# Casting the gated tile's high part on ScalarE, with its low part behind the next weight chunk's low part

**Trace summary.** One profiled execution on the slowest core, in us unless ns is written; L12 is line 12 of the kernel. 1 busy time (PEld: TensorE's weight loads), 2 busy tenths in 40 slices (PEclk: granted clock), 3 DMA queues, 4 the chain that ended last, 5 costly groups with the idle time before them and its releaser, 6 DMA issues.

```text
span 2107.5 us, 33925 instructions
## 1 busy us (share of the span) xinstructions
PE 2009.1 (95%) x14347; PEld 1722.8 (82%) x14347; DVE 1505.1 (71%) x1978; ACT 742.7 (35%) x1075; POOL 250.0 (12%) x286
## 2 busy tenths in 40 slices
PE   8999988887999999999999999999999999989998
PEld 7888985554887888887698878888898998868998
DVE  6887553334789899946679889997973884666564
ACT  6554421111412121244642122123352652464343
POOL 1000002321111111400121011131000004011000
PEclk9999999999999999999999999999999999999999
DMA  9656769999665765532026576562323434315674
GB/s 282 214 170 206 249 256 390 413 408 404 201 187 178 217 197 177 182 109 77 21 82 208 166 223 206 184 188 74 108 82 109 121 99 132 124 48 159 179 195 123
DMA packets 384132, 387.30 MB, mean 184 GB/s; under 512 B 18041, under 2 KB 351342, under 8 KB 371566
## 3 DMA queue, kind: packets, MB, share of 16 engines
q1 hardware_dynamic: 355438, 304.31, 44.8%
q0 software_dynamic: 27952, 79.77, 11.3%
q10 hardware_dynamic: 592, 1.05, 0.1%
HBM read 430.68 MB, written 1.05 MB: 205 GB/s over the span
## 4 chain that ended last, share of the span: by engine, by line
PE 74%; DVE 14%; DMA 8%; ACT 2%; issue 1%; POOL 1%; SPq 0%; DVEq 0%; POOLq 0%; ACTq 0%
PE B L2382 21%; PE B L2383 21%; PE B L2384 21%; DMA WB<-in_w 5%; PE B L2842 2%; DVE MACC L1070 2%; DVE R L993 2%; DMA MADW<-in_ada_w 1%; PE B L3274 1%; DVE HF L1376 1%; DVE LO L982 1%; PE B L2877 1%; PE B L3248 1%; PE B L3259 1%; DMA W<-in_w 1%
## 5 line engine op out<-in xcount | busy, mean ns | idle before, releaser
L1070 DVE SCALAR_TENSOR_TENSOR MACC<-MADW,CS,MACC 128x1024 f32<-128x1024 f32 x224 | 288.9, 1331 | 11.9 <-DMA MADW<-in_ada_w 7.4
L2382 PE MATMUL B<-hH,HI 128*128 128x512 f32 x720 | 282.0, 392 | 2.9 <-DVE LO L982 2.9
L2384 PE MATMUL B<-hH,LO 128*128 128x512 f32 x720 | 280.3, 389 | 0.0
L2383 PE MATMUL B<-hL,HI 128*128 128x512 f32 x720 | 280.1, 389 | 0.0
L1854 ACT ACTIVATE HI<-RAW 128x2048 fp32r<-128x2048 f32 (+3 forms) x95 | 149.0, 1569 | 188.6 <-PE B L2384 153.7
L982 DVE TENSOR_TENSOR LO<-RAW,HI 128x2048 fp32r<-128x2048 f32 (+3 forms) x95 | 176.2, 1855 | 27.8 <-ACT HI L1854 25.6
L2152 ACT ACTIVATE T<-B 128x512 f32<-128x512 f32 (+1 forms) x71 | 37.8, 532 | 431.5 <-PE B L2384 431.4
L2382 PE MATMUL B<-aH,HI 128*128 128x512 f32 x462 | 180.6, 391 | 2.9 <-DVE LO L982 2.9
L2383 PE MATMUL B<-aL,HI 128*128 128x512 f32 x462 | 179.8, 389 | 0.0
L2384 PE MATMUL B<-aH,LO 128*128 128x512 f32 x462 | 179.8, 389 | 0.0
L2382 PEld LDWEIGHTS B<-hH,HI 128*128 128x128 f32 x720 | 135.1, 188 | 31.5 <-DVE LO L982 3.2
(11 more groups left out here) (612 smaller groups left out, 5593.7 us busy)
## 6 DMA issues: line engine op xcount, KB each, us to landing
MADW<-in_ada_w POOLq DMA_DIRECT2D x128, 512.0 KB, 3.9
RAW<-in_ffn_w_gu SPq DMA_DIRECT2D x86, 512.0 KB, 5.3
W<-in_w SPq DMA_DIRECT2D x31, 1024.0 KB, 10.6
WB<-in_w SPq DMA_DIRECT2D x28, 1024.0 KB, 11.7
WA<-in_w SPq DMA_DIRECT2D x17, 1024.0 KB, 10.3
RAW1R<-in_ffn_w_gu SPq DMA_DIRECT2D x30, 512.0 KB, 5.1
RAW<-in_ffn_w_down SPq DMA_DIRECT2D x36, 384.0 KB, 3.6
RAW2R<-in_ffn_w_gu SPq DMA_DIRECT2D x26, 512.0 KB, 5.1
```

The costliest lines, as they stand in the source:

```text
L1070: ins = V.scalar_tensor_tensor(MACC[:, v, :], MADW[n % 2][:], c, MACC[:, v, :], ALU.mult, ALU.add)
L2382: mm(o, wh, xh, start=first, stop=False, **more)
L2383: mm(o, wh, xl, start=False, stop=False, **more)
L2384: return mm(o, wl, xh, start=False, stop=last, **more)
```

**Starting point.**

| what | value |
|---|---|
| median of 3 runs | 2109.01 us (2107.37 to 2114.9) |
| profiled execution, its own time | 2109.25 us |
| its span in the profile | 2107.5 us |
| PE busy | 2009.1 us (95%) |
| PEld busy | 1722.8 us (82%) |
| DVE busy | 1505.1 us (71%) |
| ACT busy | 742.7 us (35%) |
| POOL busy | 250.0 us (12%) |
| mean granted TensorE clock | 0.987 |
| chain that ended last | PE 74%, DVE 14%, DMA 8%, ACT 2% |

**Reference program.**

```python
def swiglu(h, w_gu, w_down):
    g, u = jnp.split(h @ w_gu, 2, axis=-1)
    return (jax.nn.silu(g) * u) @ w_down
...
        x = x + 0.5 * mx[2][:, None] * swiglu(modulate(rms_norm(x), mx[0], mx[1]), ffn1_w_gu[layer], ffn1_w_down[layer])
        ctx = ctx + 0.5 * mc[2][:, None] * swiglu(modulate(rms_norm(ctx), mc[0], mc[1]), ffn1_w_gu[layer], ffn1_w_down[layer])
```

**Modification.** In the chunks that are computed in the ordinary way, the cast into aH moves from VectorE to ScalarE, behind the Silu of the same chunk, and waits there for VectorE's product. The subtraction into aL stays on VectorE, but moves behind the low part of the next weight chunk; that of the last chunk of a half follows the loop.

```diff
@@ -1591,6 +1591,12 @@
                 if f == 0:
                     ve.wait_ge(E["cs_ready"], 2)
                     V.tensor_reduce(PICK[:], mat(IDENT).rearrange("p (q c) -> p c q", c=CT_W), AX, ALU.add)
+                def low_hidden(j):
+
+                    got("hid_high")
+                    V.tensor_tensor(aL[:, j, :n], T[2 + j % 2][:, :n], aH[:, j, :n].bitcast(F32), ALU.subtract)\
+                        .then_inc(E["hid_ready"], 1)
+
                 for half in range(2):
                     seven = f == SEVEN_F
                     normal = SEVEN_FROM[half] if seven else FT_HALF
@@ -1601,6 +1607,8 @@
                             low_quarters(weight_sums(half, normal))
                         elif j > 0 or half > 0:
                             prep(FFN_CHUNKS[j + 1])
+                        if j > 0:
+                            low_hidden(j - 1)
                         if planned(f, TURN_AT, half, j) is not None:
                             mod_read(planned(f, TURN_AT, half, j))
                         for n_unit in unit_list(f, half, j):
@@ -1609,8 +1617,9 @@
                         products()
                         got("silu_ready")
                         V.tensor_tensor(up[:, :n], B[2 * (j % 2) + 1][:, :n], gate[:, :n], ALU.mult).then_inc(E["gated"], 1)
-                        got("gated")
-                        split(aH[:, j, :n], aL[:, j, :n], up[:, :n], "hid_ready")
+                        t.next("gated")
+                    if normal:
+                        low_hidden(normal - 1)
                     if seven:
                         if half == 0:
                             blend(4)
@@ -2150,6 +2159,8 @@
                         act.wait_ge(E["gated"], t.at("gated", min(1, t.n["gated"] - 1)))
                         t.next("gated")
                         A.activation(T[j % 2][:, :n], B[2 * (j % 2)][:, :n], ACT.Silu).then_inc(E["silu_ready"], 1)
+                        act.wait_ge(E["gated"], t.at("gated"))
+                        A.activation(aH[:, j, :n], T[2 + j % 2][:, :n], ACT.Copy).then_inc(E["hid_high"], 1)
                         last_use = t.use()
                         if seven and 1 <= j < 4:
                             blend(j - 1)
```

**After the run.** Change in run time: +2.7%.

The changed kernel takes 2166.31 us (median; 2162.41 to 2169.55) against 2108.19 us of the kernel before in the same sessions: 58 us more, a ratio of 1.0269 with a 95% interval of 1.0247 to 1.0291. The profiled execution's span is 2167.8 us (2107.5 before).

What follows compares the result with a forecast made beforehand. It took TensorE to bound blocks 0 and 1, with VectorE nearly full; 8 and 14 us per block, together 44, plus perhaps 3 in the last block, raise 2109 us to 2156, range 2128 to 2180.

Steps and rivals of the forecast that it cites:

- What bounds the stage: Gate-and-up chunks of blocks 0 and 1: TensorE sets the time, VectorE nearly as full (92.57 of 103 us, 111.27 of 118).
- The chain: Blocks 0 and 1: product, tile cast, weight cast, then low part take 3.3 us, were 1.80; VectorE's round grows 2.1 us.
- Hand-overs between the engines: Between VectorE's product, ScalarE's two casts and the next low part: 0.2 us in all, part of the 3.3 us.
- The saving: Gate-and-up chunks: moving the cast into aH to ScalarE takes 0.43 us per chunk off VectorE.
- The sum: Blocks 0 and 1: 21 and 23 us needed per half, 11 and 16 missing after slack, counted as 8 and 14; together 44.
- the lead of the prepared chunks: Gate-and-up halves: a weight chunk's low part may come about 5 us late before TensorE waits, mostly paid back later.
- The idle time of the second half: Second half of the first block's gate-and-up chunks: 6.7 us of VectorE slack against the longer rounds.
- The chunk's time: Gate-and-up chunks of the first two blocks: a chunk takes 10.88 us, as 118 us hold 11.
- The down projections: Where the down projection begins, the delay taken up by weight chunks' lateness of about 5 us is mostly paid back.
- Block 3: Last block, TensorE 58.46 of 62 us, VectorE 41.47: it has the slack and gives perhaps 3 us.
- The way to the other side: Lead and VectorE's idle time swallow the chain, TensorE never waits, time stays at 2109 us; within 0.5% had chance 0.09.

**Why the prediction was right in its mechanism, and where its sizes were off.**

The main cause of the 58 us is the order of ScalarE's queue. The changed kernel puts the cast of the gated tile, which waits for VectorE's product, ahead of the cast of the next weight chunk, which before had started right behind the Silu. The kernel with that order took 2166.31 us. With that order alone reversed, it took 2111.67 us against 2108.86 before (ratio 1.0009, interval 0.9999 to 1.002), with the cast still on ScalarE and the low part still in its new place. The forecast of 2156 us had this mechanism and was 10 us short.

- *What bounds the stage.* The prediction said that TensorE sets the time in the gate-and-up chunks of blocks 0 and 1, with VectorE nearly as full. Both held, and that is why the wait tells: after the change VectorE's product starts without waiting for TensorE, and VectorE's round (10.97 us with four modulation sums) is the pace.
- *The chain.* Forecast was 3.3 us from the product's start to the next low part, and 2.1 us more per round. Measured: 3.18 us, and about 1.9 us (10.97 against 10.88 less 1.83 of waiting). From the start of each step to the start of the next, the product takes 0.71 us, the tile's cast 0.54 and the weight cast 1.93. Hand-overs between the engines, put at 0.2 us without a row, show as 0.03 us each. The tile's cast itself shows as 0.63 us, but the next instruction starts 0.54 us after it. With a second cast of the same size in the chain, a round grew by 0.52 us and the kernel took 2189.5 us, 23 more.
- *The saving.* The 0.43 us that VectorE no longer spends per chunk gain nothing: with ScalarE's order reversed, when the saving is there and the chain is not, the time is that of before. VectorE then just waits longer for TensorE (2.77 and 2.41 us in two rounds in a row; 2.18 and 1.83 before).
- *The sum, the step that was mis-sized.* The prediction counted 10 and 11 longer rounds in the two halves of a block (21 and 23 us), took off VectorE's idle time (10.4 and 6.7 us), and took off another 3 and 2 us for the lead of the prepared chunks: 8 and 14 us per block. The traces have 10 such rounds in each half, and in the last of them VectorE waits 1.44 us for ScalarE in place of 2.51, so some 18 us were added per half (an estimate: nine times 1.9 and once 0.9). What could take them in was the time that VectorE's products had waited for TensorE, behind the first product of a half: 8.7 and 2.7 us in block 0, 9.1 and 1.8 in block 1. After the change none of these products waits. The estimate leaves 9 and 15 us, then 9 and 16; measured are 9.4 and 15.6 us in block 0, 9.1 and 15.5 in block 1. So too much was added, too much was taken off for idle time, and the lead gave nothing that can be seen at the last product. These errors partly cancelled, which is luck. The two blocks' gate-and-up chunks cost 49.6 us, not 44.
- *The idle time of the second half.* Of the 6.7 us only 2.7 were waits for TensorE in block 0. Another 2.0 were waits for a DMA, and the rest were short gaps between instructions.
- *The chunk's time.* The 10.88 us are right as the distance of two products (616.53 and 627.41 us), but they do not follow from 118 us that hold 11 chunks, which gives 10.73. The sum does not use them.
- *The down projections.* Nothing was added for them. They brought another 4.3 and 2.4 us in block 0, -0.4 and 2.3 in block 1. Those of block 0's first half carry sums as well (VectorE was busy for 66.57 of 73 us there before), which leaves little room to make a delay good; no run isolates this.
- *Block 3.* 3 us were counted; it is 60.18 us late at its first product and 60.00 at its last. Before, VectorE had waited 2.03 us for TensorE in nearly every round there; after the change that wait is gone and the round is still 5.44 us, so the slack took in the whole chain. It was only just enough: with the second cast the round became 5.58 us. 3 us came instead between the first product of block 2 and that of block 3, and which step brought them was not looked into by a run. That the number counted for block 3 comes back there is chance.
- *The way to the other side.* Idle time and lead did not swallow the chain: of some 18 us added per half they took about 9 in the first halves and 2 to 3 in the second.

The tile's low part shows how causes combine. Moved behind the weight's low part, with the cast left on VectorE, the kernel took 2106.68 us: no cost. With the cast moved and the low part left directly behind it, 2139.1 us. Both together, 2166.31 us: the tile's low part could have filled the wait, and behind it, it comes on top.

The page "PSUM — Partial Sum Buffer" of the Trainium skill, section "Engine vs sequencer instructions", says that the queues of ScalarE, VectorE and GpSimd are strict FIFO. By that rule a weight cast behind a waiting tile cast has to wait too, and the trace agrees: ScalarE stood 8.06 us until the product ended, and the weight cast started 0.54 us behind the tile's cast.

**What to carry to other kernels.**

Before moving an operation to an idle engine, look at what stands behind it in that engine's queue: an operation that waits for a late result delays all the early work behind it. Put work that runs ahead (weight casts) in front, and what waits for the current tile behind it. On an engine that is nine tenths busy, count the new idle time per round against its slack. Here 0.43 us less work per round was worth nothing, as TensorE set the pace, and 2.5 us of idle time in each round cost most of the 58 us. Take as slack only the waits that the change can fill: in the second halves, where 6.7 us stood idle, it was 2 to 3 us.

**What the runs showed of the hardware that was not expected.**

TensorE's busy time rose by 28 us (2009.1 to 2037.2) with the same 14347 matmuls. The timeline of TensorE in the changed kernel shows where most of it arises, behind a wait for a low part:

```profile
608.24 0.79 PE L2393 MATMUL B<-hH,HI 128*128 128x512 f32 x1 [3.48 <-DVE LO L982]
608.83 0.63 PE L2394 MATMUL B<-hL,HI 128*128 128x512 f32 x1
...
610.96 0.63 PE L2393 MATMUL B<-hH,HI 128*128 128x512 f32 x1
611.39 0.47 PE L2394 MATMUL B<-hL,HI 128*128 128x512 f32 x1
611.69 0.39 PE L2395 MATMUL B<-hH,LO 128*128 128x512 f32 x1
611.92 0.39 PE L2393 MATMUL B<-hH,HI 128*128 128x512 f32 x1
```

The windows of the same stretch (granted clock in the column behind POOL):

```profile
608.24:611.40 3.16, 3.16 (x8) 2.48 (x9) 3.06 (x4) 0.00 (x0) 0.53 (x1) 0.50 0.43 105
611.40:614.00 2.60, 2.60 (x13) 2.15 (x12) 1.89 (x3) 0.67 (x2) 0.53 (x1) 0.97 0.61 202
```

After 3.48 us without work, TensorE ran 8 matmuls at a granted clock of 0.50, the 1.2 GHz level, one every 0.43 us, and then one every 0.23 us. Ten such stretches, of 8 to 14 matmuls, lie in blocks 0 and 1 of the changed kernel, seven of them in the gate-and-up halves and three where a down projection begins; the kernel before has none there. With some 100 matmuls that take 0.2 us longer each, they make about 20 of the 28 us (an estimate from these rows). The page "TensorE: Matmul & The Clock Gate", Part 1, of the Trainium skill gives 426.7 ns from start to start for 512 columns at the low level, and the trace agrees (0.43 us).

In the gate-and-up halves the trace shows no cost of this: behind the first product of a half, none of VectorE's products waits for TensorE. Where a down projection begins it may count: behind a wait of 3.08 us 14 matmuls ran slow from 694.12 to 700 us, 14 x 0.2 = 2.8 us, and VectorE then waited 2.12 us for TensorE at 704.80. Both are read from the trace alone; no run isolates what the clock costs.
